# Reordered helper work on four engines, and GpSimd's long subtractions made as two halves

## What was changed

- POOL's subtractions and squares over 840 or 1024 columns (the w_lo, x_lo, mn_lo, z_lo operations with three axes, the chunk squares and their first sums) are issued as two operations of half the tiles.
- In each recurrence step DVE makes the three convolution taps ahead of the input gate instead of behind it. The gains of the first 8 weight items are all made by DVE and spread over steps 0 to 3; POOL made two of them.
- The sample token's state (a times h0 plus b) is made once for all 8 tiles by DVE, instead of tile by tile by POOL; POOL's last products stand behind two and four more weight items.
- The sign turn of the sinks goes from DVE to ACT; the squares and the gain of the memory go from ACT to POOL.
- Layer 1's norm is two operations of DVE over four tiles each, with the gain folded into the K/V weights and made for x1n by ACT. The outputs' first two tiles are interleaved. ACT multiplies the final gain ahead of the last norm, DVE then makes y in two operations.

```diff
+U_ITEMS = {0: (3, 4), 1: (5,), 2: (6,), 3: (7,)}
-GAINED = list(range(J_Q0, J_M0)) + list(range(J_G0, J_O0, 2))
+GAINED = list(range(J_Q0, J_M0, 2)) + list(range(J_G0, J_O0, 2)) + [J_KV, J_KV + 1]
...
-            for n in range(KT):
+            first_outputs(0, ((0, range(10)), (1, range(10)), (0, range(10, NI)), (1, range(10, NI))))
+            for n in range(2, KT):
                 output(0, n, range(NI))
...
-                if n == LAST + 2:
-                    act.wait_ge(mem_ld, 16)
-                    act.wait_ge(ss_done, ss_of_chunk(NPRE))
-                    f(m.msq[:, :, :], m.mn_raw[0][:, :, :], ACT.Square).then_inc(sq_done, 1)
...
                 f(m.y[:, n, :], m.x1[:, n, W:NF], ACT.Copy, scale=prm(n, R_FG)).then_inc(y_gained, 1)
...
+                for j in U_ITEMS.get(n, ()):
+                    gain(j)
+                if 1 <= n <= STEPS:
+                    for k in range(1, CONV_W):
+                        conv_tap(n - 1, k)
                 if BEHIND <= n < STEPS + BEHIND:
                     input_gate(n - BEHIND)
                     one_less_square(n - BEHIND)
-                if n == 4:
-                    v.wait_ge(sink_ld, 32)
-                    nc.vector.tensor_scalar(m.nsink_bc[:, :], m.nsink_bc[:, :], -1.0, None, ALU.mult)
-                    nc.vector.tensor_scalar(m.nsink8[:, :], m.nsink8[:, :], -1.0, None, ALU.mult)
-                if n < 3:
-                    gain(n + 3)
-                if 1 <= n <= STEPS:
-                    for k in range(1, CONV_W):
-                        conv_tap(n - 1, k)
...
-            for k in range(KT):
-                normed(KVN, m.kvn_raw, m.x1[:, k, :], R_KVG, m.rs[1][:, 0:NF], k, (KT - 1,))
-            for k in range(KT):
-                normed(X1N, m.x1n_raw, m.x1[:, k, W:NF], R_G + 1, m.rs[1][:, W:NF], k, (KT - 1,))
+            for h in range(2):
+                tt(m.kvn_raw[:, half(h), :], m.x1[:, half(h), :], over_tiles(m.rs[1][:, 0:NF], half(h)), ALU.mult).then_inc(n_raw[KVN], 1)
...
+            def in_halves(dst, a, b, op):
+
+                n = dst.shape[1] // 2
+                for e in (slice(0, n), slice(n, 2 * n)):
+                    last = tt(dst[:, e, :], a[:, e, :], b[:, e, :], op)
+                return last
+
             def low(dst, raw, hi, done):
-                tt(dst, raw, hi.bitcast(F32), ALU.subtract).then_inc(done, 1)
+                if len(dst.shape) == 3:
+                    last = in_halves(dst, raw, hi.bitcast(F32), ALU.subtract)
+                else:
+                    last = tt(dst, raw, hi.bitcast(F32), ALU.subtract)
+                last.then_inc(done, 1)
...
                 b = m.m1[:, s % RING_B, 0:w]
-                last = tt(b, b, m.q2[:, s % RING, 0:w], ALU.mult)
-                if s >= LAST:
-
-
-                    a = m.aa[:, s % RING_A, NF - 1:NF]
-                    own.link(last)
-                    own.link(tt(m.ah0[:, :], a, m.prm[:, s % KT, R_H0:R_H0 + 1], ALU.mult))
-                    own.link(tt(b[:, NF - 1:NF], b[:, NF - 1:NF], m.ah0[:, :], ALU.add))
-                    last = nc.gpsimd.memset(a, 0.0)
-                last.then_inc(b_ready, 1)
+                tt(b, b, m.q2[:, s % RING, 0:w], ALU.mult).then_inc(b_ready, 1)
...
-            for s in b_at(END):
-                scan_input(s)
-            for j in range(END - (STEPS - AHEAD + 1), J_G0 + AHEAD):
-                weights(j)
+
+            late, j = b_at(END), END - (STEPS - AHEAD + 1)
+            for first, s in ((J_M0 + 5, late[0:2]), (J_M0 + 7, late[2:]), (J_G0 + AHEAD, [])):
+                for j in range(j, first):
+                    weights(j)
+                j = first
+                for q in s:
+                    scan_input(q)
```

More of the change, by code:

```diff
@@ L550, in item @@
                     for q, (a, b) in enumerate(((m.w_hi, hi), (m.w_hi, lo), (m.w_lo, hi))):
-                        last = mm(m.bank[p % 2][:, 0:n], a[s][:, k, :], b[:, k, o:o + n], start=(k == 0 and q == 0), stop=(k == KT - 1 and q == 2))
+                        last = mm(bank_of(p)[:, 0:n], a[s][:, k, :], b[:, k, o:o + n], start=(k == 0 and q == 0), stop=(k == KT - 1 and q == 2))
                 last.then_inc(item_done, 1)
@@ L679, in gate_phase @@
                     if i >= NI:
-                        output(1, 0, between[i - NI])
+                        first_outputs(1, between[i - NI])
             def output(l, n, ks):
@@ L698, in output, with first_outputs @@
                         last = mm(m.bank[p % 2][:, 0:w], a[s][:, b, :], z[l][:, k, :], start=(k == 0 and q == 0), stop=(k == NI - 1 and q == 2))
-                    if b == KT - 1:
+                    if (n, k) == (0, NI - 1) or b == KT - 1 and (n, k) != (1, NI - KT - 1):
                         last.then_inc(item_done, 1)
+            def first_outputs(l, parts):
+                for n, ks in parts:
+                    output(l, n, ks)
             pe.wait_ge(ids, 1)
@@ L735, in pe_program @@
                     over_residual(0)
[L737 removed]
+            pe.wait_ge(n_lo[KVN], 2)
             for i in range(2):
@@ L748, in pe_program @@
                     scores(1, 0)
-            gate_phase(1, m.x1n_lo, m.x1n_hi, 0, (range(6), range(6, 9), range(9, NI)))
-            for n in range(1, KT):
+            gate_phase(1, m.x1n_lo, m.x1n_hi, 0, (((0, range(8)),), ((1, range(8)), (0, range(8, 9))), ((0, range(9, 10)), (1, range(8, 10)))))
+            first_outputs(1, ((0, range(10, NI)), (1, range(10, NI))))
+            for n in range(2, KT):
                 output(1, n, range(NI))
@@ L845, in memory_result @@
                     memory_values(l, t - 6)
[L847 to L852, removed]
             def memory_high(h):
-                act.wait_ge(n_raw[MEM[0]], 4 * h + 4)
+                act.wait_ge(n_raw[MEM[0]], h + 1)
                 f(m.mn_hi[0][:, half(h), :], m.mn_raw[0][:, half(h), :], ACT.Copy).then_inc(n_hi[MEM[0]], 1)
@@ L963, in act_program @@
             input_weights(2)
+            f(m.spare2[:, 0:1], m.eps[:, 0:1], ACT.Tanh)
             for n in range(STEPS + 2):
@@ L972, in act_program @@
                     first_tap(n)
-                if n < 5:
-                    input_weights(n + 3)
-                if n == LAST + 2:
-                    act.wait_ge(mem_ld, 16)
-                    act.wait_ge(ss_done, ss_of_chunk(NPRE))
-                    f(m.msq[:, :, :], m.mn_raw[0][:, :, :], ACT.Square).then_inc(sq_done, 1)
+                if n == KT:
+                    act.wait_ge(sink_ld, 32)
+                    for x in (m.nsink_bc, m.nsink8):
+                        f(x[:, :], x[:, :], ACT.Copy, scale=-1.0).then_inc(sinks_turned, 1)
+                for j in U_ITEMS.get(n, ()):
+                    input_weights(j)
                 if c < NPRE:
@@ L1017, in act_program @@
                     rms(SS_X1, m.rs[1][:, 0:NF])
[L1018 to L1021, removed]
+                if t in (3, 4):
+                    normed_high(KVN, m.kvn_hi, m.kvn_raw, t - 3)
+                if t in (5, 6):
+                    for k in range(4 * t - 20, 4 * t - 16):
+                        f(m.x1n_raw[:, k, :], m.kvn_raw[:, k, W:NF], ACT.Copy, scale=prm(k, R_G + 1)).then_inc(n_raw[X1N], 1)
+                if t == 7:
+                    act.wait_ge(n_raw[X1N], KT)
+                    f(m.x1n_hi[:, :, :], m.x1n_raw[:, :, :], ACT.Copy).then_inc(n_hi[X1N], 1)
             memory_values(1, 2)
@@ L1043, in act_program @@
                 output_squares(1, n)
+                f(m.y[:, n, :], m.x1[:, n, W:NF], ACT.Copy, scale=prm(n, R_FG)).then_inc(y_gained, 1)
             rms(SS_X2, m.rs[0][:, 0:N1])
@@ L1172, in scan, with states @@
                         v.wait_ge(ss_done, SS_MEM)
-                    nc.vector.tensor_tensor_scan(m.h_fin[:, i, :], a[:, 0:NF], b[:, 0:NF], before, ALU.mult, ALU.add).then_inc(scan_done, 1)
+                    nc.vector.tensor_tensor_scan(m.h_fin[:, i, 0:NF - 1], a[:, 0:NF - 1], b[:, 0:NF - 1], before, ALU.mult, ALU.add).then_inc(scan_done, 1)
+            def states():
+                v.wait_ge(scan_done, STEPS)
+                assert LAST % RING_B == 0 and LAST % RING_A == RING_A - 1
+                h0, e = m.prm[:, :, R_H0], NF - 1
+                tt(m.ah0[:, 0:1], m.aa[:, RING_A - 1, e:e + 1], h0[:, 0:1], ALU.mult)
+                c_.link(tt(m.ah0[:, 1:KT], m.aa[:, 0:KT - 1, e], h0[:, 1:KT], ALU.mult))
+                c_.link(tt(m.h_fin[:, :, e], m.ah0[:, :], m.m1[:, 0:KT, e], ALU.add))
+                nc.vector.tensor_copy(m.st_out[:, :, 0], m.h_fin[:, :, LOC - 1])
+                nc.vector.tensor_copy(m.st_out[:, :, 4], m.h_fin[:, :, e]).then_inc(states_ready, 1)
             def normed(x, dst, src, gain_row, r, k, ready=(3, 7)):
@@ L1401, in dve_program @@
                 weights(J_M0 + 3 + t)
-                for s in late[t:t + 1]:
-                    scan(s)
                 memory_result(t)
+                if 1 <= t <= len(late):
+                    scan(late[t - 1])
                 if t > 2:
```

(63 more changed lines are left out.)

84 lines of the change are left out of this document (39 added, 45 removed).

## The computation

```python
hn = rmsnorm(x, norm_g[l])
u, g_main, q_mem, g_mem = jnp.split(hn @ w_in[l], ...)
if l == 0:
    uc, cbuf = causal_conv(u, conv0[l], conv_w[l], conv_b[l])       # 4 taps
    r = sigmoid(block_diag(uc, wa) + ba); i = sigmoid(block_diag(uc, wx) + bx)
    log_a = -8 * r * softplus(-lam); a = exp(log_a)
    b = sqrt(-expm1(2 * log_a)) * (i * uc)
    y = scan(h = a * h + b, h0)                                     # over time
else:
    k, v = split(rmsnorm(x, kv_norm_g) @ w_kv)                      # shared window K/V, rope
    y = sink_attend(rope(u), k, v, mask, sinks)
om = softmax(q_mem @ mk.T * 128**-0.5) @ mv      # mk, mv = split(rmsnorm(mem, mem_norm_g[l]) @ w_mem_kv[l])
x = x + concat(y * silu(g_main), om * silu(g_mem)) @ w_out[l]
# at the end: rmsnorm(x, final_g)
```

## Baseline

| what | value |
|---|---|
| time, median of 3 runs | 661.64 us (660.83 to 661.93) |
| the profiled execution's own time | 660.27 us |
| its span on the slowest core | 658.5 us (cores 655.4 to 658.5) |
| TensorE (PE) busy | 602.3 us, 91% |
| DVE, ACT, POOL busy | 441.4, 410.9, 469.9 us |
| chain of work that ended last | PE 38%, DVE 20%, POOL 16%, ACT 14%, issue 9% |
| 20 to 90 us (first steps) | PE busy 62.4 of 70 |
| 140 to 240 us (steady steps) | PE busy 94.1 of 100, POOL 81.1 |
| 260 to 280 us (last steps) | PE busy 14.5 of 20, ACT 19.8, POOL 19.0 |
| 300 to 320 us (items M0) | PE busy 11.2 of 20, POOL 18.6 |
| 440 to 460 us (end of O0, begin of M1) | PE busy 20.0 of 20, POOL 19.2 |
| 640 to 658 us (end) | PE busy 7.8 of 18 |

### Profiler output for the unedited kernel

One profiled execution on the slowest core, in us unless ns is written; L12 is line 12 of the kernel. 1 busy time (PEld: TensorE's weight loads), 2 busy tenths in 40 slices (PEclk: granted clock), 3 DMA queues, 4 the chain that ended last, 5 costly groups with the idle time before them and its releaser, 6 DMA issues.

```text
span 658.5 us, 10102 instructions; the slowest of 8 cores (655.4 to 658.5 us)
## 1 busy us (share of the span) xinstructions
PE 602.3 (91%) x3804; PEld 535.7 (81%) x3804; DVE 441.4 (67%) x678; ACT 410.9 (62%) x700; POOL 469.9 (71%) x368
## 2 busy tenths in 40 slices
PE   9896999899899899793999998999899998998993
PEld 7785887787678688593999988999899997887893
DVE  6557778998998999887467675210941567999113
ACT  4485979779779799972366464342555534767520
POOL 1799578879878739999633678779499734464692
PEclk9897999899999999798899998999989988999998
DMA  8800200200200232132453242435645531222301
GB/s 232 277 1 0 106 1 0 106 1 0 99 1 0 97 97 98 62 129 96 161 196 125 92 169 92 167 129 186 196 158 185 162 125 65 97 87 75 115 14 65
DMA packets 19152, 66.96 MB, mean 102 GB/s; under 512 B 2464, under 2 KB 4384, under 8 KB 18720
## 3 DMA queue, kind: packets, MB, share of 16 engines
q1 hardware_dynamic: 19104, 66.32, 30.2%
HBM read 62.86 MB, written 3.46 MB: 101 GB/s over the span
## 4 chain that ended last, share of the span: by engine, by line
PE 38%; DVE 20%; POOL 16%; ACT 14%; issue 9%; DMA 2%; SPq 0%; DVEq 0%; ACTq 0%; POOLq 0%
PE bank L551 13%; PE bank L698 12%; PE bank L468 7%; POOL w_lo L1450 3%; DVE uc L1145 3%; DVE tg L1214 2%; POOL m L1531 2%; ACT P L890 2%; PE bank L520 2%; POOL x_lo L1450 2%; ACT thr L808 2%; DMA x_raw<-in_x 2%; POOL a L1513 2%; DVE h L1168 1%; DVE kvn_raw L1176 1%
## 5 line engine op out<-in xcount | busy, mean ns | idle before, releaser
L1450 POOL TENSOR_TENSOR w_lo<-w_raw,w_hi 128x1024 fp32r<-128x1024 f32 x84 | 213.4, 2556 | 75.8 <-ACT w_hi L792 72.2
L468 PE MATMUL bank<-x_hi,w_hi 128*128 128x420 f32 (+1 forms) x312 | 116.5, 373 | 3.1 <-POOL w_lo L1450 1.7
L468 PE MATMUL bank<-x_lo,w_hi 128*128 128x420 f32 (+1 forms) x312 | 110.8, 355 | 0.0
L468 PE MATMUL bank<-x_hi,w_lo 128*128 128x420 f32 (+1 forms) x312 | 110.7, 355 | 0.0
L792 ACT ACTIVATE w_hi<-w_raw 128x1024 fp32r<-128x1024 f32 x82 | 84.8, 1050 | 32.6 <-DVE w_raw L1061 23.8
L468 PEld LDWEIGHTS bank<-x_hi,w_hi 128*128 128x128 f32 x312 | 59.7, 191 | 27.8 <-issue 22.8
L1145 DVE SCALAR_TENSOR_TENSOR uc<-bank,prm,uc 128x416 f32<-128x416 f32 (+1 forms) x120 | 77.1, 642 | 2.5
L1513 POOL TENSOR_TENSOR a<-aa 128x416 f32<-128x416 f32 (+1 forms) x40 | 44.8, 1121 | 38.6 <-ACT bank L815 38.6
L808 ACT ACTIVATE thr<-bank,dvp 64x416 f32<-64x416 f32 (+1 forms) x80 | 47.9, 599 | 34.6 <-PE bank L520 33.5
L698 PE MATMUL bank<-z_hi,w_hi 128*128 128x388 f32 (+1 forms) x192 | 61.0, 318 | 2.9 <-POOL z_lo L1450 2.8
L468 PEld LDWEIGHTS bank<-x_lo,w_hi 128*128 128x128 f32 x312 | 59.9, 192 | 1.5 <-issue 0.5
(11 more groups left out here) (214 smaller groups left out, 1588.5 us busy)
## 6 DMA issues: line engine op xcount, KB each, us to landing
w_raw<-in_w SPq DMA_DIRECT2D x90, 512.0 KB, 3.5
x_raw<-in_x SPq DMA_DIRECT2D x8, 840.0 KB, 8.3
mn_raw<-in_mem_T SPq DMA_DIRECT2D x2, 1024.0 KB, 5.2
x_raw<-in_x SPq DMA_DIRECT2D x2, 784.0 KB, 6.6
x_res<-in_x_res SPq DMA_DIRECT2D x1, 1552.0 KB, 8.2
ks<-in_cache_k SPq DMA_DIRECT2D x2, 512.0 KB, 5.0
vs<-in_cache_v SPq DMA_DIRECT2D x2, 512.0 KB, 5.8
out_mem_k<-mem_kT SPq DMA_DIRECT2D x2, 512.0 KB, 3.3
```

The costliest lines, as they stand in the source:

```text
L468: last = mm(U[n % 3][:, 0:w], a[i][:, k, :], b, start=(k == 0 and q == 0), stop=(k == KT - 1 and q == 2))
L1450: tt(dst, raw, hi.bitcast(F32), ALU.subtract).then_inc(done, 1)
```

## Measured

The kernel now needs 1.5% less time.

The kernel after took 651.38 us (650.12 to 653.20), against 661.52 us for the kernel before on the same chip: ratio 0.9853, 95% interval 0.9832 to 0.9875, about 10 us less. Its profiled execution spans 648.3 us on the slowest core (before 658.5).

What follows compares the result with a forecast made beforehand. PE was taken to bound the kernel, with 56 us idle to win from. The sum was 661.6 - 6 (first steps) - 6 (memory items) - 3 (norm, outputs, end) + 2 (halves) = 648.6, given as 650 us, range 641 to 661.

Steps and rivals of the forecast that it cites:

- the main cause: Memory items: h0 operations off POOL and weights ahead of the last products shorten PE's 8.6 us w_lo wait; 6 us won.
- The first steps: First recurrence steps: taps ahead of the input gate, two gains off POOL, sign turns off DVE; 6 us won.
- The halves: POOL's long operations in two: 0.19 us more per pair, about 24 us of POOL, mostly idle time; 2 us lost.
- Layer 1's norm: Norm ahead of layer 1's memory and K/V items: perhaps 1 us won, one of three such gains.
- Outputs and end: Interleaved outputs and the shorter end of the kernel: perhaps 1 us won each.
- The strongest way to the other side: Steady steps and from 440 us on: halves make POOL the pacing engine, about 666 us; slower given 0.12.

Runs made afterwards that it cites:

- the second run of the kernel after: The kernel after, unchanged, measured again on one chip beside the same kernel with POOL's operations whole: ratio 0.9821 to the kernel before.

## Looking back

### Why the prediction was right, and where it was not

650 us was forecast and 651.4 measured. That the number is so near is luck in part: the main cause held, but errors of both signs met in the sum.

**The main cause held: the chain for the sample state h0 on POOL.** I said that PE's wait of 8.6 us for a subtracted weight in the memory items came from POOL's last products with their one-column h0 operations, and counted 6 us for taking them away. With that edit alone in the kernel before, the time fell by 1.06% (ratio 0.9894, interval 0.9863 to 0.9925), 7.0 us of the 10, and the wait was 1.2 us. With the chain put back into the kernel after, the ratio to before was 0.9947 instead of 0.982 to 0.985. Weights ahead of the last products, which I counted with it, are worth about 3 us more: 654.2 us without that order. The stage of the first four memory items went from 22.6 to 13.6 us, 9 us where I had counted 6.

**The first steps: right sign, wrong size, and a loss that I did not see.** I put most of the 17.1 us of PE's waits for the convolution taps in the first steps and counted 6 us for moving the taps ahead of the input gate, for the two weight gains taken off POOL and for the sign turns. Only one of the eight waits lay there, with 5.1 us, and PE's idle time from 20 to 90 us, 7.6 us, had no room for more than half of the 17.1. The first eight steps won 1.5 us on the first core and 0.4 by the medians of the cores; the 28 steady steps behind them lost 7.0 (169.2 to 176.2). This is the step that failed. The waits for the taps went, and three waits of 3.5 us for the low part of the next chunk's x came in their place. With the taps behind the gate again the kernel took 645.9 us, ratio 0.9741: beside the halves, the order that I priced as a gain cost about 5 us. Beside whole operations it cost nothing there (169.1 us for the steady steps), and the first eight steps then won 5.3 us on the first core and 3.4 by the medians. So 3 to 5 of the 6 us were there to win, and the halves took most of them.

**The halves: net near nothing, and behind it two large terms.** I counted 0.19 us for each pair of halves of POOL's long operations and 2 us lost in all, with a word that DVE's small operations may pass sooner. A pair of the weights cost 0.33 us more than a whole operation in the mean (2.89 against 2.56), and the last two of POOL's subtractions of 840 columns ahead of a chunk took 2.86 and 2.81 us instead of 1.98 and 1.99. With all operations whole again step 36 came 10.7 us earlier, and the kernel ended level (ratio 0.9831 against 0.9821 on one chip), since the gate stages of both layers took 9.4 us longer on the first core. With whole operations up to the memory items and halves only for the weights behind them, the kernel took 641.9 us, ratio 0.9682. So the halves gain some 9 us in the gate stages, where DVE makes row maxima for the softmax, and cost about as much in the recurrence.

The costs of the taps' order and of the halves in the recurrence do not add: each alone left the steady steps at 169 to 171 us, both together 176. The traces show where the 7 us lie. From step 15 to step 17, from 23 to 25 and from 31 to 33, where one chunk follows another, the kernel after needs 50.9 us and the kernel before 43.6. Over the 28 steady steps PE was idle 11.3 us in the kernel after, 8.4 with the taps behind the gate and 7.6 with whole operations; and it was busy 164.8, 162.6 and 161.4 us with the same matmuls, at a mean granted clock of 0.97, 0.98 and 0.99. So about half of the loss is waiting and half is a lower clock. Of the waiting, a part is seen on POOL: its three subtractions of one chunk take 8.6 us in the kernel after, 7.9 with the taps behind and 6.8 with whole operations. Beside the second of the three, made whole (1.99 us), DVE's scan takes 2.3 us; beside its two halves (2.9 us) it takes 1.4, as if it got in at the joint and POOL, for whose result PE waits, paid for it. That is read from these times and no run isolates it, and why the two edits together cost more than each by itself stays open.

**Layer 1's norm: wrong sign.** I counted 1 us won. In every run that has the new norm, the memory and K/V items of layer 1 took 40.8 to 41.7 us on the first core; before 37.9. DVE makes the normed rows in 5.35 us instead of 9.2, but the subtraction now stands behind ACT's copies with the gain, which ACT makes between its other work. DVE's timeline of the kernel after:

```profile
455.57 5.35 DVE L1440 TENSOR_TENSOR kvn_raw<-x,rstd 128x1552 f32<-128x1552 f32 x2
469.29 2.04 DVE L1074 TENSOR_TENSOR kvn_lo<-kvn_raw,kvn_hi 128x1552 fp32r<-128x1552 f32 x1 [5.00 <-ACT x1n_raw L1027]
472.61 2.71 DVE L1074 TENSOR_TENSOR kvn_lo<-kvn_raw,kvn_hi 128x1552 fp32r<-128x1552 f32 x1 [1.28 <-ACT x1n_raw L1027]
```

DVE sat idle 5.00 us for ACT, and PE waited 3.9 us for the last subtraction, at 475.3.

**Outputs and end: right, the outputs too small.** I counted 1 us each. The output of layer 0 took 50.9 us on the first core in every run with the interleaved first two tiles, 4.4 less than before, and 55.1 to 56.6 in those without; the waits for z's low part (2.2 us) are gone and with them a stretch at a lower granted clock (0.83 from 400 to 410 us before, 1.00 after). No run isolates this edit. The end from PE's last matmul on is 1.7 us shorter.

**The strongest way to the other side** was that the halves make POOL the pacing engine in the steady steps and from the output of layer 0 on. The first half of it happened, at the joints between chunks and together with the new order of the taps (7 us). The second did not: from 410 to 420 us and from 430 to 440 POOL was busy 10.0 of 10 us, and PE 10.0 of 10 as well.

### What to carry to other kernels

When one engine's timeline shows many operations of one column linked by waits ahead of work that the tensor engine needs, batch them and move them away: here this was 7 of 10 us. Before a sum of waits is given to a stage, look where each of them lies: of 17.1 us only 5.1 lay where I put most. Price a split operation by stage, since its cost (the splitting engine's own time) and its gain (small operations of another engine that pass at the joint) lie in different places; here a choice by stage was worth some 10 us over halves everywhere and over whole operations everywhere. And before a wait is removed, look at which transfer or operation is due right behind it.

### What the runs showed of the hardware that I had not expected

- Small operations of DVE can end with POOL's running operation. In the gate stage of layer 1 two columns took 1.93 us beside a w_lo of 2.34 us and 0.85 us beside one of two halves. The Trainium skill, GPSIMD Engine Reference, section 8 (Key points), says that GpSimd shares its SBUF interfaces with VectorE, with contention for VectorE's instructions in a 2-port mode or with two SBUF inputs. The trace agrees in that VectorE's two columns took longer beside the longer GpSimd operation; which of the two cases the scalar operations here are, no run here shows.
- A joint in POOL's work does not always let DVE in. With the halves alone in the kernel before, a sign turn of 16 columns took 6.05 us on all eight cores, and one of 2 columns behind it 5.40 us on four cores; they passed neither between the halves nor between two operations issued back to back, and ended where POOL's stretch of work ended. On the other four cores the 2 columns took 0.15 us. In the kernel before the two took 1.83 and 1.99 us.
- Between two long operations of DVE and POOL a joint changes which of them is held up. Beside a whole subtraction of 840 columns (1.99 us), the second of the three ahead of a chunk, DVE's scan took 2.3 us; beside two halves (2.9 us together) it took 1.4.
- Behind a wait of 3.9 us PE ran at the lower of its two levels for a while (1.2 against 2.4 GHz). These are the first matmuls of the K/V items on the first core, in the second run of the kernel after. From 476.4 to 479.3 us they start 0.32 us apart at a granted clock of 0.50, and from 479.8 on 0.18 us apart at 1.00:

```profile
475.69 0.44 PE L563 MATMUL bank<-kvn_hi,w_hi 128*128 128x388 f32 x1 [3.91 <-DVE kvn_lo L1074]
...
476.43 0.53 PE L563 MATMUL bank<-kvn_hi,w_hi 128*128 128x388 f32 x1
476.75 0.52 PE L563 MATMUL bank<-kvn_lo,w_hi 128*128 128x388 f32 x1
```

The two K/V items took 10.4 us at a mean granted clock of 0.84, where the kernel before took 8.8 at 1.00: the wait cost 3.9 us and then 1.6 more.
